# Expert results scattered to their tokens' rows, and a mixer's output products grouped by shape

## Chip, cores and metric

The kernel runs on one core of a Trainium2 chip. The metric is the device time in microseconds of one execution. Engine names are those of the profile: PE is TensorE, PEld its weight loads, DVE VectorE, ACT ScalarE, POOL GpSimd, SP SyncE.

## What is computed

A network of two layers over 512 tokens of width 1024, all float32. Each layer is a mixer followed by a mixture of 32 experts; a normalisation ends the network. The first mixer joins RWKV-7 and HGRN2 heads, the second gated delta-rule and mLSTM heads. The expert part, cut to what matters:

```python
g_idx = top_1(softmax(xt @ w_group))                    # one of 4 groups
f_val, f_idx = top_2(fine logits of the 8 experts of that group)
gate = p_top * softmax(f_val)                           # two gates for each token
hid = silu(xt @ w_gate[e]) * (xt @ w_up[e])             # D_MODEL 1024 -> D_EXPERT 256
y  += combine[:, e] * (hid @ w_down[e])                 # for the two experts of each token
```

So 512 tokens give 1024 pairs of token and expert in each layer.

## The kernel before

The program is a sequence of blocks, one after the other, each with its own instruction list for every engine: constants, first mixer, experts of layer 0, second mixer, experts of layer 1, final norm. In a block the engines are ordered by semaphores alone; within an engine's list the order is that of the code.

**Routing block** (in moe, L1395 to L1582). DVE picks the two experts of each token, PE ranks the tokens of each expert, and DVE computes the sorted slot of each pair. POOL scatters the 512 normalised token rows to slot order in DRAM, twice, by eight indirect DMAs (L1420). SP loads them back as eight tiles (L1406), PE transposes them (L1455) and DVE scales them into xs (L1572). While POOL scatters, DVE goes on: it makes the table of tail tiles (L1527 to L1553) and y_rows, the row at which each pair's result will lie (L1555 to L1566).

**Expert block** (L1585 to L1777). An expert works on a window of 64 slots that starts at its first pair. Experts 0 to 30 are unrolled; expert 31 and all overflow windows are the tail, a loop whose count is read from the table. The weights of an expert are three transfers of 1 MB (gate, up, down) into a ring of four places; the first four experts are loaded during the end of the mixer (L1329), and SP asks for expert e when expert e-4 has freed its place (L1607 to L1612). POOL copies the window (L1641), PE makes gate and up (L1658), transposes the product (L1663) and projects down (L1668); DVE copies the result into one of eight buffers (L1752); POOL stores it (L1635) as a plain DMA to a block of 64 rows in DRAM:

```python
def row_block(e):
    return rows[bass.ds(e * WIN, WIN), :].rearrange("s (h c) -> h s c", h=2)
```

A result is 128 partitions by 512 columns: the left half of each slot's row in partitions 0 to 63, the right half in 64 to 127. A block is stored whole, used slots or not; the used ones come first. The tail's result goes through DVE L1777 and is stored from ACT (L1728), which then waits for all stores and raises all_stored.

**Fetch block** (L1782 to L1808). POOL gathers the two result rows of each token by eight indirect DMAs (L1789), DVE adds them to h with their gates (L1797), ACT squares for the next norm (L225).

Rows of the result area that no block writes could be gathered, so the first mixer zeroes the spill rows by four DMAs of 1 MB from SP (L417), and DVE waits for them at L619.

**Output products of the first mixer** (hgrn, L1201 to L1217). For each of four chunks of 128 tokens PE makes, for each i of 4, two products over 64 rows (L1210, the state part, g = 0 and 1) and then two over 128 rows (L1214, the part within the chunk) into the same places of banks 4 and 5; each bank is done at i = 3. Each float32 product shows as two matmuls. Then come the state products (L1221), and ahead of a chunk's output products the weights of the next chunk (L1181).

Of the kernel before, what the change touches and what calls it, by code (L numbers as in the profile page):

```python
# [7 lines left out]
F32 = mybir.dt.float32  # L8
# [7 lines left out]
P = 128  # L16
D = 1024
# [12 lines left out]
TAILS = 1 + SLOTS // WIN  # L30
Y_BUFS = 8
BIG = 1e30
RING_END = RING * 3 * KD * DE
ZEROS = 4 * T
# [30 lines left out]
class Build:  # L65


    def __init__(self, nc, dram, out, ctx):
# [19 lines left out]
        self.y_rows = nc.dram_tensor("moe_y_rows", (WIN * (E + TAILS - 1), D), F32, kind="Internal").ap()  # L88
# [45 lines left out]
def constants(b):  # L134

    nc, d = b.nc, b.dram
    with ExitStack() as ctx:
# [68 lines left out]
        def _(dve):  # L206
            nc.vector.memset(rows[:, :, :], 0.0).then_inc(rows_zero, 1)
            nc.vector.memset(b.ring[:, RING_END - ZEROS:RING_END], 0.0)
# [170 lines left out]
def even_project(b, m):  # L379
# [13 lines left out]
    with nc.Block() as block:  # L393
# [6 lines left out]
        exps, zeroed, diagonal = b.sem("even_exps"), b.sem("even_zeroed"), b.sem("even_diagonal")  # L400
# [192 lines left out]
        def _(dve):  # L593
# [25 lines left out]
            dve.wait_ge(zeroed, 16 * (WIN * (TAILS - 1) * D // (P * ZEROS)))  # L619
# [392 lines left out]
def hgrn(b, m):  # L1012
# [24 lines left out]
    with nc.Block() as block:  # L1037
# [127 lines left out]
        def _(pe):  # L1165
# [35 lines left out]
            for c in range(NT):  # L1201
# [6 lines left out]
                for i in range(4):  # L1208
                    for g in range(2):
                        nc.tensor.matmul(b.bank[4 + g][:, 64 * i:64 * i + 64], QE[64 * g:64 * g + 64, i, P * c:P * c + P],  # L1210
                                         S[64 * g:64 * g + 64, i, :], start=True, stop=False)
                    for g in range(2):
                        h = 2 * i + g
                        last = nc.tensor.matmul(b.bank[4 + g][:, 64 * i:64 * i + 64], AT[:, c % 2, 4 * g + i, :],  # L1214
                                                m.I[:, c, 64 * h:64 * h + 64], start=False, stop=True)
                        if i == 3:
                            last.then_inc(o_made, 1)  # L1217
# [114 lines left out]
def moe(b, layer):  # L1332
# [10 lines left out]
    with ExitStack() as ctx:  # L1343
# [30 lines left out]
        x_rows, rows = b.x_rows, b.y_rows  # L1374
# [6 lines left out]
        slot_rows, y_rows = sb("slot_rows", 2 * NT, dt=U32), sb("y_rows", 2 * NT, dt=U32)  # L1381
# [13 lines left out]
        with nc.Block() as block:  # L1395
            ids, scored, turned_in, exps, ranked = (sem(n) for n in ("ids", "scored", "turned_in", "exps", "ranked"))
            chosen, e1 = sem("chosen"), sem("e1")
# [11 lines left out]
            def _(pool):  # L1409
                nc.gpsimd.iota(key[:, 0, :].bitcast(I32), [[-1, E]], base=E, channel_multiplier=0).then_inc(ids, 1)  # L1410
                nc.gpsimd.iota(key[:, 1, 0:8].bitcast(I32), [[WIN, 8]], base=WIN, channel_multiplier=0).then_inc(ids, 1)
                nc.gpsimd.iota(windows_int, [[1, E]], base=0, channel_multiplier=0).then_inc(ids, 1)
                nc.gpsimd.tensor_copy(before, b.before[:, :]).then_inc(masks, 1)
# [9 lines left out]
            def _(pe):  # L1423
# [23 lines left out]

                for n in range(8):
# [20 lines left out]
            def _(dve):  # L1469
# [9 lines left out]
                dve.wait_ge(ids, 3)  # L1479
# [59 lines left out]
                def over_tails(t):  # L1539
# [8 lines left out]
                                            table_f[:, START:START + TAILS], ALU.mult, ALU.add))  # L1548
                V.tensor_copy(table_f[:, START:START + 1], off[:, E - 1:E])
# [1002 lines left out]
```

## Time and profile before

| | us |
|---|---|
| median of 3 runs | 1573.62 (1571.77 to 1573.69) |
| the profiled execution | 1569.76 |
| its span | 1567.5 |
| PE busy, DVE busy, ACT busy, POOL busy | 1233.7, 534.7, 259.3, 137.9 |

The profiled execution is 3.9 us under the median, and 2.3 us of it lie outside the span. Busy shares are averages over stages with different limits: the mixers are long runs of matmuls, while the two expert stages (about 528 to 790 us and 1270 to 1534 us) load 192 blocks of weights of 1024 KB each.

### The profile page before, as it was taken

How to read it: one execution, taken by the hardware profiler on the slowest of the kernel's cores; microseconds unless marked ns; L12 is line 12 of the kernel's file. 1: busy time of each engine (PE TensorE's matmuls, PEld its weight loads, DVE VectorE, ACT ScalarE, POOL GpSimd, SP SyncE). 2: the span in 40 equal slices, each digit the busy share in tenths (PEclk: the TensorE clock that was granted, in tenths of full speed). 3: DMA queues.
4: the chain of work that ended last, by engine and by line, in shares of the span. 5: the costliest groups of instructions: out<-in, count | busy, mean ns of one | idle time of the engine just before them, and what ended most of it. 6: DMA issues, size and time to landing. Idle time of an engine off the chain costs nothing. (4 is left out here: it accounts for less than half of the span.)

```text
span 1567.5 us, 21378 instructions
## 1 busy us (share of the span) xinstructions
PE 1233.7 (79%) x9050; PEld 763.8 (49%) x9050; DVE 534.7 (34%) x1028; ACT 259.3 (17%) x436; POOL 137.9 (9%) x203
## 2 busy tenths in 40 slices
PE   5999999968793787777619999999788288677770
PEld 3445446967442664554414444546553166455550
DVE  2466533354416311111144325702631531111113
ACT  2432132131011000000023136012411100000001
POOL 0000000000002121111120000000000212111112
PEclk9999999985796899999959999999999699999995
DMA  6312230030073699999851211220316369999985
GB/s 256 108 54 81 81 81 2 2 108 2 33 290 109 243 400 402 403 402 401 325 180 71 80 54 54 68 80 1 108 64 258 120 247 402 402 403 401 402 309 180
DMA packets 128469, 300.40 MB, mean 192 GB/s; under 512 B 62159, under 2 KB 63286, under 8 KB 111478
## 3 DMA queue, kind: packets, MB, share of 16 engines
q1 hardware_dynamic: 90066, 265.24, 44.2%
q0 software_dynamic: 37472, 33.26, 6.6%
q8 instruction: 72, 1.18, 0.3%
q10 hardware_dynamic: 836, 0.54, 0.1%
q14 instruction: 23, 0.19, 0.0%
HBM read 264.97 MB, written 33.82 MB: 191 GB/s over the span
## 5 line engine op out<-in xcount | busy, mean ns | idle before, releaser
L1658 PE MATMUL psum<-ring,moe_spare 128*64 128x128 f32 x4096 | 270.4, 289 | 115.3 <-issue 91.6
L1658 PEld LDWEIGHTS psum<-ring,moe_spare 128*64 128x64 f32 x4096 | 242.5, 145 | 174.3 <-issue 136.4
L1977 PE MATMUL psum<-ring,w_odd 128*128 128x512 f32 x448 | 192.6, 592 | 0.0
L487 PE MATMUL psum<-ring,w_even 128*128 128x512 f32 x416 | 179.4, 592 | 1.6 <-PEq L234 1.0
L1977 PEld LDWEIGHTS psum<-ring,w_odd 128*128 128x128 f32 x448 | 85.0, 190 | 106.7 <-issue 106.7
L487 PEld LDWEIGHTS psum<-ring,w_even 128*128 128x128 f32 x416 | 78.9, 190 | 100.5 <-issue 99.7
L1668 PE MATMUL psum<-ring,moe_spare 128*64 128x512 f32 x512 | 120.9, 593 | 2.7 <-DVE moe_spare L1741 2.7
L1721 ACT ACTIVATE moe_spare<-psum 128x128 f32<-128x128 f32 x62 | 17.2, 278 | 460.8 <-PE psum L1658 460.8
L1741 DVE COPY moe_spare<-psum 128x128 f32<-128x128 f32 x64 | 18.6, 291 | 190.7 <-PE psum L1663 190.7
L1752 DVE COPY moe_hT<-psum 128x512 f32<-128x512 f32 x62 | 42.9, 691 | 90.8 <-PE psum L1668 90.8
L1738 DVE TENSOR_TENSOR moe_spare<-moe_spare,psum 128x128 f32<-128x128 f32 x64 | 18.5, 288 | 144.6 <-PE psum L1658 144.6
L1641 POOL COPY moe_spare<-moe_xs 128x512 f32 x62 | 38.2, 617 | 300.2 <-PE psum L1658 257.0
L1635 POOL DMA_DIRECT2D moe_y_rows<-moe_hT x62 | 49.8, 803 | 134.6 <-DVE moe_hT L1752 134.6
L1668 PEld LDWEIGHTS psum<-ring,moe_spare 128*64 128x64 f32 x512 | 34.6, 137 | 39.7 <-issue 39.0
L282 PE MATMUL psum<-ident,ring 128*128 128x128 f32 x64 | 14.7, 406 | 38.4 <-DVE ring L266 38.4
L1455 PE MATMUL psum<-ident,moe_hT 128*128 128x128 f32 x64 | 11.4, 351 | 40.9 <-DMA moe_hT<-moe_x_rows 40.8
L1410 POOL IOTA moe_xs<- 128x32 int32 x2 | 0.3, 156 | 425.5 <-POOLq L234 425.5
L1278 DVE TENSOR_TENSOR h<-h,psum 128x512 f32<-128x512 f32 x16 | 11.0, 688 | 73.9 <-PE psum L1268 73.9
L282 PEld LDWEIGHTS psum<-ident,ring 128*128 128x128 f32 x64 | 12.6, 219 | 41.5 <-DVE ring L266 41.5
L1455 PEld LDWEIGHTS psum<-ident,moe_hT 128*128 128x128 f32 x64 | 10.6, 210 | 41.5 <-DMA moe_hT<-moe_x_rows 41.5
L1268 PE MATMUL psum<-w_odd,Vo 128*128 128x512 f32 x64 | 28.1, 592 | 0.0
L1268 PE MATMUL psum<-w_even,F 128*128 128x512 f32 x64 | 28.1, 592 | 0.0
(509 smaller groups left out, 1495.9 us busy)
## 6 DMA issues: line engine op xcount, KB each, us to landing
ring<-in_moe_w_gate SPq DMA_DIRECT2D x64, 1024.0 KB, 24.7
ring<-in_moe_w_up SPq DMA_DIRECT2D x64, 1024.0 KB, 24.3
ring<-in_moe_w_down SPq DMA_DIRECT2D x64, 1024.0 KB, 23.7
w_odd<-in_od_w_in SPq DMA_DIRECT2D x8, 2048.0 KB, 8.2
moe_y_rows<-moe_hT POOLq DMA_DIRECT2D x62, 256.0 KB, 24.2
w_even<-in_ev_w_in SPq DMA_DIRECT2D x7, 2048.0 KB, 8.2
moe_y_rows<-ring SPq DMA_DIRECT2D x4, 1024.0 KB, 7.3
w_even<-in_ev_w_out SPq DMA_DIRECT2D x2, 2048.0 KB, 10.6
```

The source lines that it names most:

```text
L282: last = nc.tensor.transpose(b.bank[k % 4][:, P * i:P * i + P], by_k[:, i, k, :], b.ident[:, :])
L487: last = nc.tensor.matmul(bank, w[:, k, P * jj:P * jj + P], m.hT[:, k, :], start=(k == 0), stop=(k == KD - 1))
L1268: last = nc.tensor.matmul(b.bank[4 * n + i][:, :], y(k)[:, P * i:P * i + P], w[:, n, k, :], start=(k == 0), stop=(k == KD - 1))
L1455: last = nc.tensor.transpose(b.bank[2 + item % 6][:, P * q:P * q + P], staged[n].rearrange("p (q k) -> p k q", k=KD)[:, 4 * half + q, :], ...
L1635: pool.dma_start(row_block(e), y[e % Y_BUFS]).then_inc(stored[e % Y_BUFS], 16)
L1641: nc.gpsimd.tensor_copy(xw[e % 2], xs[:, :, bass.ds(at, WIN)]).then_inc(xw_ready, 1)
L1658: last = nc.tensor.matmul(bank[WIN * f:WIN * f + WIN, 0:P], x[:, k, :], w[:, k, P * f:P * f + P], start=(k == 0), stop=(k == KD - 1))
L1668: made = nc.tensor.matmul(in_y[WIN * half:WIN * half + WIN, :], hid_T[:, f, :], w_down[:, s, f, 512 * half:512 * half + 512], start=(f == ...
L1738: nc.vector.tensor_tensor(hid[:, :], silu, in_up[:, 0:P], ALU.mult).then_inc(ready, 1)
L1741: nc.vector.tensor_copy(hid_T[:, :, :], in_turned[:, 0:P].rearrange("p (f s) -> p f s", f=2)).then_inc(ready, 1)
L1752: nc.vector.tensor_copy(y[e % Y_BUFS], in_y).then_inc(y_ready, 1)
L1977: last = nc.tensor.matmul(bank, w[:, k, P * j:P * j + P], m.hT[:, k, :], start=(k == 0), stop=(k == KD - 1))
```

## The change

Results no longer go to blocks of rows but straight to a row for each pair: y_rows becomes 2048 half rows, and half h of token t's result for its choice w lies at row 1024 w + 2 t + h. The list dest holds, for each partition of each of 48 result tiles, that row, or a number past the bounds where the slot is unused; such a row is dropped by the bounds check. POOL makes three more iotas for it, DVE eleven more instructions in the chain behind slot_rows, one clamp in the table and five ahead of the chain, less two casts, and PE eight products of a slot selector with a tile selector. The store of an expert becomes an indirect DMA of POOL with dest as index. The tail's window copy and its store both move to POOL, in the order shown; DVE copies one column of dest first. The fetch becomes eight plain DMAs of SP. The zeroing of the spill rows goes. In the first mixer the eight 64-row products of a chunk come first, then the eight 128-row ones, bank by bank.

```diff
@@ expert results: where they go
-        self.y_rows = nc.dram_tensor("moe_y_rows", (WIN * (E + TAILS - 1), D), F32, kind="Internal").ap()
+        self.y_rows = nc.dram_tensor("moe_y_rows", (2 * Y_TOP, D // 2), F32, kind="Internal").ap()
...
-            def row_block(e):
-                return rows[bass.ds(e * WIN, WIN), :].rearrange("s (h c) -> h s c", h=2)
...
+                def scatter(result, to):
+                    return nc.gpsimd.indirect_dma_start(rows, bass.IndirectOffsetOnAxis(to, 0), result, None,
+                                                        bounds_check=2 * Y_TOP - 1, oob_is_err=False)
                 def store(e):
                     pool.wait_ge(y_ready, e + 1)
-                    pool.dma_start(row_block(e), y[e % Y_BUFS]).then_inc(stored[e % Y_BUFS], 16)
+                    scatter(y[e % Y_BUFS], dest[:, e:e + 1]).then_inc(stored[e % Y_BUFS], 16)
@@ the routing block: the list dest (DVE and PE)
+                pe.wait_ge(placed, 1)
+                for n in range(2 * NT):
+                    last = nc.tensor.matmul(b.bank[0][:, 256:256 + TILES], in_slot[:, n, :], in_tile[:, n, :],
+                                            start=(n == 0), stop=(n == 2 * NT - 1))
+                last.then_inc(inverted, 1)
...
-                    link(V.reduce_sum(slot1[:, :], key[:, :, :], AX.X))
-                    link(V.tensor_copy(y_rows[:, NT * which:NT * which + NT], slot1[:, :]))
+                    link(V.reduce_sum(position[:, NT * which:NT * which + NT], key[:, :, :], AX.X))
...
+                link(V.tensor_tensor(in_tile, rows_of(position[:, :], TILES), each(tile_from[:, :], TILES), ALU.is_ge))
+                link(V.reduce_sum(tile_of[:, :], in_tile, AX.X))
+                link(V.tensor_scalar(tile_of[:, :], tile_of[:, :], 1.0, float(WIN), ALU.subtract, ALU.mult))
+                link(V.tensor_tensor(position[:, :], position[:, :], tile_of[:, :], ALU.subtract))
+                link(V.tensor_tensor(in_tile, rows_of(tile_of[:, :], TILES), each(tile_from[:, :], TILES), ALU.is_equal))
+                link(V.tensor_tensor(in_tile, in_tile, rows_of(token_of[:, :], TILES), ALU.mult))
+                V.tensor_tensor(in_slot, rows_of(position[:, :], P), each(slot_ids, P), ALU.is_equal).then_inc(placed, 1)
+                dve.wait_ge(inverted, 1)
+                link(V.tensor_copy(dest_f[:, :], b.bank[0][:, 256:256 + TILES]))
+                link(V.tensor_scalar(none[:, :], dest_f[:, :], 0.0, float(4 * Y_TOP), ALU.is_equal, ALU.mult))
+                link(V.scalar_tensor_tensor(dest_f[:, :], dest_f[:, :], half_less_1[:, :], none[:, :], ALU.add, ALU.add))
+                link(V.tensor_copy(dest[:, :], dest_f[:, :]))
@@ the tail: its copy and its store, both on POOL; ScalarE's store and its waits are gone
+                tail_copy(look_up(pool, START, 0, SLOTS))
                 for e in range(LAST - 3, LAST):
                     store(e)
+                with pool.Fori(0, look_up(pool, TOTAL, 1, TAILS)) as t:
+                    pool.wait_ge(tail_y_ready, t + 2)
+                    pool.sem_inc(tail_seen, 1)
+                    scatter(tail_y, tail_dest[:, :]).then_inc(tail_stored, 16)
+                    at = look_up(pool, START + 1 + t, 0, SLOTS)
+                    pool.wait_ge(tail_up, t + 2)
+                    tail_copy(at)
+                    pool.wait_ge(tail_stored, 16 * t + 16)
+                    pool.sem_inc(tail_free, 1)
...
-                    dve.wait_ge(tail_stored, 16 * t + 16)
+                    dve.wait_ge(tail_free, t + 1)
+                    nc.vector.tensor_copy(tail_dest[:, :], dest[:, bass.ds(LAST + t, 1)]).then_inc(tail_to, 1)
+                    dve.wait_ge(tail_to, t + 1)
                     nc.vector.tensor_copy(tail_y, in_y).then_inc(tail_y_ready, 1)
@@ fetching the results
-            @block.gpsimd
-            def _(pool):
-                pool.wait_ge(all_stored, 1)
+            @block.sync
+            def _(sp):
+                by_choice = b.y_rows.rearrange("(w i p h) c -> w i p (h c)", w=2, i=NT, h=2)
+                sp.wait_ge(all_stored, 1)
...
-                        nc.gpsimd.indirect_dma_start(result[:, i, :], None, rows[:, :],
-                                                     bass.IndirectOffsetOnAxis(row, 0)).then_inc(fetched[i], 16)
+                        sp.dma_start(result[:, i, :], by_choice[which, i]).then_inc(fetched[i], 16)
@@ first mixer, output products of a chunk
                 for i in range(4):
                     for g in range(2):
                         nc.tensor.matmul(b.bank[4 + g][:, 64 * i:64 * i + 64], QE[64 * g:64 * g + 64, i, P * c:P * c + P],
-                                         S[64 * g:64 * g + 64, i, :], start=True, stop=False)
-                    for g in range(2):
+                                         S[64 * g:64 * g + 64, i, :], start=(i == 0), stop=False, skip_group_check=True)
+                for g in range(2):
+                    for i in range(4):
...
@@ first mixer, projections: the zeroing of the spill rows is gone
-            spill = b.y_rows[WIN * E:WIN * (E + TAILS - 1), :].rearrange("(p q r) n -> q p (r n)", p=P, r=ZEROS // D)
-            for q in range(spill.shape[0]):
-                sp.dma_start(spill[q], b.ring[:, RING_END - ZEROS:RING_END]).then_inc(zeroed, 16)
...
-            dve.wait_ge(zeroed, 16 * (WIN * (TAILS - 1) * D // (P * ZEROS)))
```

## Rows read from the trace of the kernel before

**Rows 1.** The page: GB/s moved in 40 equal slices of the span.
```profile
GB/s 256 108 54 81 81 81 2 2 108 2 33 290 109 243 400 402 403 402 401 325 180 71 80 54 54 68 80 1 108 64 258 120 247 402 402 403 401 402 309 180
```

**Rows 2.** DMA queues, 560 to 770 us: packets, MB, share of 16 engines.
```profile
q1 hardware_dynamic: 13735, 77.30, 91.1%
q0 software_dynamic: 13715, 6.94, 11.4%
...
moe_y_rows<-moe_hT POOLq DMA_DIRECT2D x25, 256.0 KB, 25.3
```

**Rows 3.** Timeline, early and late in layer 0's expert block: start, length.
```profile
537.61 0.62 POOL L1641 COPY moe_spare<-moe_xs 128x512 f32 x1 [3.28 <-PE psum L1658]
...
540.30 0.90 POOL L1635 DMA_DIRECT2D moe_y_rows<-moe_hT  x1 [2.07 <-DVE moe_hT L1752]
...
543.23 0.62 POOL L1641 COPY moe_spare<-moe_xs 128x512 f32 x1 [2.03 <-PE psum L1658]
...
767.10 1.97 PE L1658 MATMUL psum<-ring,moe_spare 128*64 128x128 f32 x32 [1.26 <-DMA ring<-in_moe_w_up]
```

**Rows 4.** DMA queues, 497 to 507 us: the scatter of token rows.
```profile
q0 software_dynamic: 848, 3.13, 79.9%
```

**Rows 5.** Source line 1420, the same scatters: issue length, time to landing.
```profile
L1420 POOL DMA_INDIRECT moe_x_rows<-moe_xn,moe_slot_rows x16: 959/966/1167, 496.8 to 1247.1; - x16
...
DMA to landing us min/median/max: 3.5/4.2/4.7
```

**Rows 6.** DMA queues, 776 to 780 us: expert stores alone.
```profile
q0 software_dynamic: 702, 0.30, 33.4%
```

**Rows 7.** DMA queues, 786 to 790 us: the tail's store alone.
```profile
q10 hardware_dynamic: 86, 0.17, 11.3%
```

**Rows 8.** Timeline of layer 0 from the tail's result to the last addition.
```profile
781.00 0.69 DVE L1777 COPY moe_spare<-psum 128x512 f32<-128x512 f32 x1 [2.30 <-PE psum L1668]
781.88 1.16 ACTq L1728 DMA_DIRECT2D moe_y_rows<-moe_spare  x1
790.94 1.04 POOL L1789 DMA_INDIRECT moe_xn<-moe_y_rows  x1 [15.20 <-PEq L1782]
...
807.50 1.28 DVE L1797 SCALAR_TENSOR_TENSOR h<-moe_hT,moe_gate,h 128x1024 f32<-128x1024 f32 x1
```

**Rows 9.** Timeline of the routing block, layer 0.
```profile
499.10 0.72 DVE L1544 TENSOR_REDUCE moe_table_f<-moe_xs 128x17 f32<-128x544 f32 x1
...
505.87 0.48 DVE L1567 MEMSET moe_xs<- 128x512 f32 x1 [0.17 <-DVE moe_y_rows L1566]
...
510.60 1.75 SPq L1406 DMA_DIRECT2D moe_hT<-moe_x_rows  x4
...
513.89 5.56 PE L1455 MATMUL psum<-ident,moe_hT 128*128 128x128 f32 x32 [20.03 <-DMA moe_hT<-moe_x_rows]
515.05 0.69 DVE L1572 TENSOR_TENSOR moe_xs<-psum,par 128x512 f32<-128x512 f32 x1 [8.70 <-PE psum L1455]
...
523.05 0.97 PEld L1455 LDWEIGHTS psum<-ident,moe_spare 128*128 128x128 f32 x8 [0.28 <-DMA moe_spare<-moe_x_rows]
```

**Rows 10.** Timeline, first mixer's output products at chunk 0.
```profile
358.45 0.69 PE L1210 MATMUL psum<-low,ring 64*128 64x64 f32 x4
...
365.11 1.12 PE L1221 MATMUL psum<-I,ring 128*64 128x64 f32 x16
```

**Rows 11.** Timeline, earlier groups of the same shapes in the first mixer.
```profile
280.54 1.04 PE L856 MATMUL psum<-rw_state,EA 64*128 64x64 f32 x16
...
281.50 2.00 PE L861 MATMUL psum<-ring,w_even 128*128 128x64 f32 x16
...
283.43 1.11 PE L868 MATMUL psum<-rw_state,ring 64*128 64x64 f32 x16
```

**Rows 12.** Two stretches by engine: 358 to 396 us, 280 to 290 us.
```profile
358.00:396.00 38.00, 36.07 (x426) 31.24 (x424) 16.81 (x21) 7.89 (x12) 0.00 (x0) 0.50 0.01 2
280.00:290.00 10.00, 9.78 (x143) 9.24 (x139) 2.63 (x5) 1.36 (x3) 0.00 (x0) 1.00 0.00 0
```

More of the change, by code:

```diff
@@ L30 @@
 TAILS = 1 + SLOTS // WIN
+TILES = E - 1 + TAILS
+Y_TOP = 2 * T
 Y_BUFS = 8
@@ L1373, in moe @@
         OFF, EXPERT, START, TOTAL = 0, E, E + TAILS, E + 2 * TAILS
-        x_rows, rows = b.x_rows, b.y_rows
+        x_rows, rows = b.x_rows, b.y_rows[:, :]
         silu, hid = spare[:, 0, 0:P], spare[:, 0, P:2 * P]
@@ L1477, in over_tiles @@
                     return t.rearrange("p (o e) -> p o e", o=1).broadcast_to([P, NT, n])
-                dve.wait_ge(ids, 3)
+                dve.wait_ge(ids, 6)
+                V.tensor_copy(token_of[:, :], ids_int[:, 0:2 * NT])
+                V.tensor_copy(tile_from[:, :], ids_int[:, 2 * NT:2 * NT + TILES])
+                V.tensor_copy(slot_ids, ids_int[:, 2 * NT + TILES:])
+                V.memset(half_less_1[0:64, :], -1.0)
+                V.memset(half_less_1[64:P, :], 0.0)
                 V.tensor_copy(windows[:, :], windows_int)
@@ L1590, in moe @@
                 sem(f"tail_{n}") for n in ("xw", "gate", "up", "silu", "hid", "turned", "hid_T", "low", "high", "y_ready"))
-            stored, tail_stored = [sem(f"stored{n}") for n in range(Y_BUFS)], sem("tail_stored")
-            all_stored = sem("all_stored")
+            stored, tail_stored, tail_free = [sem(f"stored{n}") for n in range(Y_BUFS)], sem("tail_stored"), sem("tail_free")
+            all_stored, tail_to, tail_seen = sem("all_stored"), sem("tail_to"), sem("tail_seen")
             in_gate, in_up, in_turned, in_y = b.bank[0:4]
@@ L1644, in _ @@
                 pool.wait_ge(up_made, LAST - 1)
-                with pool.Fori(0, look_up(pool, TOTAL, 1, TAILS)) as t:
-                    at = look_up(pool, START + t, 0, SLOTS)
-                    pool.wait_ge(tail_up, t + 1)
-                    nc.gpsimd.tensor_copy(xw[LAST % 2], xs[:, :, bass.ds(at, WIN)]).then_inc(tail_xw, 1)
+                tail_copy(look_up(pool, START, 0, SLOTS))
                 for e in range(LAST - 3, LAST):
                     store(e)
+                with pool.Fori(0, look_up(pool, TOTAL, 1, TAILS)) as t:
[7 more added lines that the diff above has]
+                    pool.sem_inc(tail_free, 1)
+                for n in range(Y_BUFS):
+                    pool.wait_ge(stored[n], 16 * len(range(n, LAST, Y_BUFS)))
+                pool.sem_inc(all_stored, 1)
             @block.tensor
@@ L1722, in _ @@
                 act.wait_ge(hid_ready, LAST)
-                tails = look_up(act, TOTAL, 1, TAILS)
-                with act.Fori(0, tails) as t:
+                with act.Fori(0, look_up(act, TOTAL, 1, TAILS)) as t:
                     act.wait_ge(tail_gate, t + 1)
                     nc.scalar.activation(silu, in_gate[:, 0:P], ACT.Silu).then_inc(tail_silu, 1)
-                    act.wait_ge(tail_y_ready, t + 2)
-                    act.dma_start(row_block(t + LAST), tail_y).then_inc(tail_stored, 16)
-                for n in range(Y_BUFS):
-                    act.wait_ge(stored[n], 16 * len(range(n, LAST, Y_BUFS)))
-                act.wait_ge(tail_stored, 16 * tails + 16)
-                act.sem_inc(all_stored, 1)
             @block.vector
@@ L1763, in _ @@
                 take_y(LAST - 1)
-                dve.sem_inc(tail_stored, 16)
+                dve.sem_inc(tail_free, 1)
                 dve.wait_ge(y_ready, LAST)
```

34 lines of the change are left out of this document (25 added, 9 removed).

## The prediction

> **What bounds the kernel now.** I read the page first. Its row of GB/s [rows 1] shows two plateaus of 400 to 403 GB/s, and both are expert blocks. The DMA queues of the middle of one of them [rows 2] tell what fills it: the weight loads (q1) take 91.1% of the 16 engines and POOL's stores (q0) 11.4%, together 102.5%, so nothing is left. The timeline agrees: as late as 767.10 PE starts its second projection when a transfer of w_up has landed [rows 3]. So this stage lasts as long as its DMA work, and removing DMA work shortens it even where no instruction waits for a store. At its end PE, DVE, the last store and the fetch follow one another [rows 8]. The first mixer is bound otherwise: between 358 and 396 us PE is busy for 36.07 of 38 us, at a granted clock of 0.50 [rows 12], the 1.2 GHz level.
>
> **Stores in the loop.** Scaled to a total of 100%, q0 takes 11.1% of 210 us, 23.3 us; its 6.94 MB are 26.5 stores of 0.262 MB, so a store costs 0.88 us of all 16 engines [rows 2]. It is cut up: 13715 packets are 517 for each store. The loads take 186.7 us for 77.30 MB, 7.60 us for an expert's 3.15 MB. An expert thus costs 8.48 us.
>
> The new store names 128 half rows of 2 KB. The trace has no such store. The scatter of token rows is an indirect DMA too: 848 packets, of which I take 765 for its 4 KB rows (3.13 MB) and the other 83 for semaphore writes, in 79.9% of 10 us on 16 engines, 127.8 engine-us [rows 4]. The small packets cost about 0.03 each (33.4% of 4 us for 702 of them, [rows 6]), which leaves 0.164 for 4 KB and 0.082 for 2 KB. The tail's store, in packets of 2 KB, gives 0.084 [rows 7]: 11.3% of 4 us over 86. I use 0.084.
>
> ACT's tail store stands once in a layer (that of layer 0 in [rows 8]), so there is one tail pass, and 32 windows hold 2048 slots for 1024 pairs: half of all rows are unused. If they cost nothing, a store carries 64 rows: spread evenly, 4 rows and a semaphore packet for each engine, 0.37 us. But used slots come first in each half, so an engine that serves the front partitions gets more. That is a bound between 4 rows and all 8 of its share. Routing of the reference's inputs gives 22 to 41 pairs an expert in layer 0 and 16 to 49 in layer 1, so even narrow bands of partitions are unequal but seldom full. I take 5.5 rows, nearer the even end: 0.49 us. Saved: 0.88 - 0.49 = 0.39 us a store. About 27 stores are served before the last loads that PE waits for, so 10.5 us a layer, **21.0 us** in all. The bounds are 0.51 us (even, 27.6 us) and 0.18 us (all 8 rows, 0.70 us, 9.8 us).
>
> How partitions are split is told by the Trainium skill, "DMA: Bandwidth & Descriptors", section "The descriptor swizzle": an engine serves four neighbouring partitions and the four that lie 32 further. By that rule and the counts above the busiest engine would carry 5.5 rows; no row here shows whether an indirect DMA follows it.
>
> POOL's own time stays covered. A scatter takes 0.96 to 1.17 us to issue [rows 5] against 0.90 now, and 2.0 us lie between the end of a store and the next window copy even where PE is the bound [rows 3].
>
> **The tail's store.** From ACT's issue at 781.88 to the first gather at 790.94 are 9.06 us [rows 8]. Most of it is the transfer: 11.3% of 16 engines [rows 7] is two engines, since the block's outer dimension is 2, and 130 packets of 0.084 on two engines are 5.5 us. The new one runs over 16. Landing takes 3.5 to 4.7 us for four times the bytes used here [rows 5]; I take 3.5. To it come 0.3 for DVE's copy of the column and its semaphore, 0.3 for POOL's wait, 1.5 from the last packet to the first fetch as now and 0.5 for leaving POOL's loop, 6.1 in all. Saved 3.0 a layer, **6.0 us** (bounds 2 and 8). In front of it stand POOL's stores of experts 28 to 30, which now end long before. The copy of the next window (0.62 us) runs beside the flight.
>
> **The fetch.** Now 790.94 to the last addition's end at 808.78, 17.84 us [rows 8]. Eight plain loads of the same size by SP stand in the routing block: first issue at 510.60, first tile used at 513.89, eighth at 523.05, 12.45 us after the issue [rows 9]. Then two additions of 1.28 and their gap, 15.1. Saved 2.7 a layer, **5.4 us** (bounds 3 and 7).
>
> **The output products.** Sixteen 64-row and sixteen 128-row matmuls take from 358.45 to 365.11, 6.66 us [rows 10], in eight alternating groups. The same shapes in groups of 16 stand at 280.54 and 281.50, the next group at 283.43: 2.89 us [rows 11], but at a clock of 1.00 [rows 12]. At 0.50 that is 5.8. Saved 0.88 a chunk, **3.5 us** (bounds 1.5 and 5). DVE, 16.81 us busy of 38 [rows 12], doesn't take over, and everything behind it starts as much earlier.
>
> **The list of rows.** DVE's chain now ends at 505.7, then a memset; PE's transposes start at 513.89 and DVE's scaling at 515.05 [rows 9]. To be fitted in: four instructions over 384 elements (0.55 each, from 0.72 for 544), one over 1024 (1.3) and two small ones, to 509.6. PE's 16 matmuls of a 128-row shape take 2.00 at full clock [rows 11], 4.0 at half, to 513.7. Then four small instructions and the memset, 1.4, to 515.1. All hidden behind the scatter and the loads, with nothing to spare; if that cover is short, up to 1.5 us a layer. The three iotas, five conversions and the clamp lie beside PE's scores or POOL's scatters. I take **0**. Zeroing the spill rows costs nothing now (its four DMAs run beside projections that wait for no load), nor does its absence.
>
> **Sum.** 21.0 + 6.0 + 5.4 + 3.5 = 35.9 us. The profiled execution, 1569.8, would become 1533.9. The median stands 3.9 us higher: 1573.6 - 35.9 = **1538 us**.
>
> **Rivals.**
> 1. Unused rows are not dropped from the engines' work, or one engine has its 8 rows in nearly every store. For it: nothing in the trace shows an out-of-bounds row; against it: dropping is what the bounds check is asked for. The loop saves 9.8 instead of 21.0: 1549 us.
> 2. The rows fall evenly on the engines: 27.6 us in the loop, 1531 us.
> 3. The denser groups bring PE to the upper clock in the first mixer. Such groups of 16 run at 1.00 around 285 us [rows 12], while this stretch never leaves 0.50 although PE is busy for 95% of it. The stretch of 38 us would lose about 12 instead of 3.5: 1529 us.
> 4. The store's share of the engines is not what holds the loads back, and the loop gains nothing: 1559 us. Against it stands the total of 102.5% [rows 2].
> 5. Slower: POOL's descriptor work becomes the bound. It stands behind the window copy: copy at 537.61, store at 540.30 [rows 3], so a cycle is 2.7 us plus the scatter. It passes the new 8.09 us an expert at a scatter of 5.4 us, and from 6.1 us it eats all that is saved (35.9 over 54 experts). At 7 us: 54 x 1.6 = 86 us lost against 36 saved, 1624 us. Against it: 0.97 us for the same number of rows [rows 5]; for it only that the bounds check is new.
>
> **How the numbers follow.** The forecast as it stands 0.45; rivals 1 to 5 in order 0.17, 0.15, 0.12, 0.06, 0.03; 0.02 for anything else. The range 1523 to 1556 holds the forecast and rivals 1 to 3 with the bounds of the small terms; rivals 4 and 5 stay out. Within 0.2% (3 us) is about what a measurement of this kernel can't tell from no change. All cases but the fifth and part of the rest are faster by more: faster 0.94, same 0.02, slower 0.04.
>
> **What would show it.** In the loop: q0's share falls from 11.4% to about 5%, its packets from 517 a store to about 80 (144 if nothing is dropped), the period of an expert from 8.5 to 8.1 us, and the time to landing from 25.3 us to under 6. The span of both expert blocks falls by 16 us each. The gap from the tail's result to the first fetch falls to 6 us. The output products of a chunk take 5.8 us at 0.50. PE's transposes still start within 0.3 us of the first tile's landing. Wrong would be: an unchanged packet count, one in which loads still end at the old rate, a scatter of over 3 us on POOL, or a clock of 1.00 around 370 us.

## The result, and the profile after

The changed kernel takes **1520.85 us** (median of four, 1518.11 to 1526.32) beside 1572.69 for the kernel before: ratio 0.9675, 95% interval 0.9645 to 0.9706. Five more executions, taken later, gave 1515.13 to 1519.50; the median of all nine is 1518.1. The forecast was 1538, with a range down to 1523: right in direction, too small by some 17 us.

The profiled execution is the longest of the nine, 1526.3 us with a span of 1524.6, so its profile shows a loss of 42.9 us of span, not of 52. What it lacks turns out to be a matter of PE's clock (third run below).

DMA queues of the changed kernel in the middle of the first expert block, 540 to 740 us (packets, MB, share of 16 engines), beside [rows 2]:

```profile
DMA packets 16334, 83.19 MB, mean 416 GB/s; under 512 B 2488, under 2 KB 2488, under 8 KB 9890
## 3 DMA queue, kind: packets, MB, share of 16 engines
q1 hardware_dynamic: 14156, 79.38, 96.6%
q0 software_dynamic: 2160, 3.54, 4.8%
...
```

Divide q1's bytes by the time and by an expert's 3.146 MB: 79.38 MB in 200 us is an expert every 7.93 us. The same division gives 8.55 us for [rows 2] (77.30 MB in 210 us). The queues still add up to more than 100%, so the block is still bound by them, and 0.62 us an expert went out of it, not 0.39. A store is now 3.54 MB / 28 = 0.126 MB: half of 0.262, so unused rows are dropped. (q0 is POOL's queue, q1 the one that SP issues the weight loads on.)

The end of the first layer's block, beside [rows 8], and a little of the second layer's:

```profile
762.67 0.15 DVE L1823 COPY moe_tail_dest<-moe_dest 128x1 uint32 x1 [2.31 <-PE psum L1721]
762.86 0.69 DVE L1825 COPY moe_spare<-psum 128x512 f32<-128x512 f32 x1
764.41 0.98 POOL L1671 DMA_INDIRECT moe_y_rows<-moe_spare,moe_tail_dest  x1 [6.03 <-DVE moe_spare L1825]
765.37 0.64 POOL L1679 COPY moe_spare<-moe_xs 128x512 f32 x1
770.66 0.34 SPq L1837 DMA_DIRECT2D moe_xn<-moe_y_rows  x1
...
775.63 1.28 DVE L1844 SCALAR_TENSOR_TENSOR h<-moe_xn,moe_gate,h 128x1024 f32<-128x1024 f32 x1 [12.08 <-DMA moe_hT<-moe_y_rows]
...
784.78 1.28 DVE L1844 SCALAR_TENSOR_TENSOR h<-moe_hT,moe_gate,h 128x1024 f32<-128x1024 f32 x1
...
1486.46 0.69 DVE L1825 COPY moe_spare<-psum 128x512 f32<-128x512 f32 x1
...
1493.90 0.34 SPq L1837 DMA_DIRECT2D moe_xn<-moe_y_rows  x1
```

From DVE's copy of the tail's result to the first load are 7.80 us (9.94 before, by [rows 8]), in the second layer 7.44 (9.78 before). From the first load to the last addition's end are 15.40 us (17.84 before).

The routing block, beside [rows 9]:

```profile
506.82 3.65 PE L1460 MATMUL psum<-moe_xs 128*128 128x48 f32 x16 [15.76 <-DVE moe_xs L1601]
...
507.80 1.75 SPq L1413 DMA_DIRECT2D moe_hT<-moe_x_rows  x4
...
511.26 1.97 PE L1471 MATMUL psum<-ident,moe_hT 128*128 128x128 f32 x8 [0.79 <-DMA moe_hT<-moe_x_rows]
511.27 0.19 DVE L1606 CAST moe_dest<-moe_dest_f 128x48 uint32<-128x48 f32 x1
511.63 0.48 DVE L1607 MEMSET moe_xs<- 128x512 f32 x1 [0.17 <-DVE moe_dest L1606]
512.42 0.69 DVE L1612 TENSOR_TENSOR moe_xs<-psum,par 128x512 f32<-128x512 f32 x1 [0.30 <-PE psum L1471]
```

PE's inversion ends at 510.47, its transposes wait for the first tile, and DVE's first scaling waits for PE: the list of rows is just hidden. From the block's first iota to the first expert's copy the first layer takes 46.1 us before and 46.0 after.

Last, PE's timeline at the output products of one chunk, beside [rows 10], and the stretch of [rows 12] in this profile (stretch, length, busy time of PE, PE's weight loads, DVE, ACT and POOL, granted clock, DMA share, GB/s):

```profile
361.46 1.97 PE L1205 MATMUL psum<-low,ring 64*128 64x64 f32 x16
363.36 3.67 PE L1210 MATMUL psum<-I,ring 128*128 128x64 f32 x16
366.96 1.12 PE L1216 MATMUL psum<-I,ring 128*64 128x64 f32 x16
...
370.33 1.97 PE L1205 MATMUL psum<-low,ring 64*128 64x64 f32 x16
```
```profile
358.00:396.00 38.00, 34.78 (x535) 32.78 (x536) 18.14 (x23) 8.29 (x12) 0.00 (x0) 0.50 0.01 2
```

The products take 5.50 us instead of 6.66, and a chunk 8.87 instead of 10.02, at the same clock of 0.50.

### The profile page after: what moved, and what is told of

Read it like the earlier page. It is cut to its first block and busy times, and to the rows that moved or that the text cites. A ratio compares the mean times of both kernels' runs of the same rounds, so it can differ in the third digit from the quotient of the medians.

```text
span 1524.6 us, 21542 instructions
## 1 busy us (share of the span) xinstructions
PE 1229.1 (81%) x9082; PEld 764.1 (50%) x9082; DVE 543.2 (36%) x1059; ACT 259.2 (17%) x436; POOL 136.6 (9%) x197
## 5 line engine op out<-in xcount | busy, mean ns | idle before, releaser
L1711 PE MATMUL psum<-ring,moe_spare 128*64 128x128 f32 x4096 | 263.9, 284 | 93.2 <-issue 75.5
L1711 PEld LDWEIGHTS psum<-ring,moe_spare 128*64 128x64 f32 x4096 | 237.3, 143 | 150.8 <-issue 118.3
L1671 POOL DMA_INDIRECT moe_y_rows<-moe_hT,moe_dest x62 | 60.9, 981 | 164.3 <-DVE moe_hT L1798 164.3
L1798 DVE COPY moe_hT<-psum 128x512 f32<-128x512 f32 x62 | 42.9, 692 | 90.1 <-PE psum L1721 90.1
L1721 PEld LDWEIGHTS psum<-ring,moe_spare 128*64 128x64 f32 x512 | 34.6, 137 | 39.7 <-issue 39.0
L1460 PE MATMUL psum<-moe_xs 128*128 128x48 f32 x32 | 7.3, 415 | 31.7 <-DVE moe_xs L1601 31.7
L480 PE MATMUL psum<-w_even,ring 128*128 128x512 f32 x64 | 27.6, 592 | 0.0
## 6 DMA issues: line engine op xcount, KB each, us to landing
w_even<-in_ev_w_out SPq DMA_DIRECT2D x2, 2048.0 KB, 10.9
```

Source lines behind the costliest of these rows:

```text
L480: last = nc.tensor.matmul(bank, m.hT[:, k, P * j:P * j + P], w[:, k, :], start=(k == 0), stop=(k == KD - 1))
L1671: return nc.gpsimd.indirect_dma_start(rows, bass.IndirectOffsetOnAxis(to, 0), result, None, bounds_check=2 * Y_TOP - 1, oob_is_err=False)
L1711: last = nc.tensor.matmul(bank[WIN * f:WIN * f + WIN, 0:P], x[:, k, :], w[:, k, P * f:P * f + P], start=(k == 0), stop=(k == KD - 1))
L1721: made = nc.tensor.matmul(in_y[WIN * half:WIN * half + WIN, :], hid_T[:, f, :], w_down[:, s, f, 512 * half:512 * half + 512], start=(f == ...
L1798: nc.vector.tensor_copy(y[e % Y_BUFS], in_y).then_inc(y_ready, 1)
```

## The experiments

Twelve runs. Periods are of an expert in the loop, from q1's bytes as above. "The nine executions of after" have the median 1518.1.

**1. The order of the products alone.** The kernel before with the diff's hunk at L1210 and nothing else.

> The kernel before with nothing changed but the order of the output products of the first mixer. The forecast's step: a chunk's products take 5.8 us instead of 6.66, four chunks give 3.5 us, so 0.998 of the time before. The profile after reads otherwise: products of a chunk 5.50 us, a chunk's period 8.87 us instead of 10.02, so 4.6 us, 0.997. If the stretch came to the upper clock it would lose about 12 us, 0.992. If nothing of it reaches the end, 1.000.

Measured: 1559.65 us beside 1572.06, ratio 0.9935 (0.9911 to 0.9958). That is 12.4 us, far more than the products can save at one clock, while its profiled execution took 1567.4 us, 4.6 less than the median before. Its seven executions fall into two groups: 1567.4 and 1570.1 us, with mean granted clocks of 0.906 and 0.904, and five from 1557.3 to 1562.2 us, with 0.913 to 0.915. So the edit seems to have two parts, one that is always there and one that the profiled execution did not get.

**2. The products' order taken back.** The kernel after with the old, alternating loop.

```
-                    for g in range(2):
-                        nc.tensor.matmul(... QE ..., start=(i == 0), ...)
-                for g in range(2):
-                    for i in range(4):
-                        last = nc.tensor.matmul(... AT ...)
+                    for g in range(2):
+                        nc.tensor.matmul(... QE ..., start=True, stop=False)
+                    for g in range(2):
+                        last = nc.tensor.matmul(... AT ...)
```

> The kernel after with the output products of the first mixer in the old, alternating order. The same edit on the kernel before gave 12 us by the medians, while its profiled execution, in which the clock stayed at 0.50 in that stretch, gave 4.6 us. Theory A (it is the products' time alone and the rest of the 12 us was chance): 1525.5 us. Theory B (in most executions the grouped products also let the clock rise to 1.00 for a part of the stretch, which the alternating ones never do): 1532 us, and the profile shows 0.50 from 351 to 409 us without a break.

(The 351 to 409 us here and in the next expectation count from the recorder's start, 10.9 us ahead of the span's; on the profile's scale they are 340 to 398.) Measured: 1531.78 us (0.9752, 0.9733 to 0.9771), the time of theory B. The order of 32 matmuls a chunk is worth 12 to 14 us. But the profile does not show 0.50 without a break, as theory B had it:

```profile
379.77 0.44 PE L1205 MATMUL psum<-low,ring 64*128 64x64 f32 x4
380.14 0.66 PE L1209 MATMUL psum<-I,ring 128*128 128x64 f32 x4
```
```profile
378.00:388.00 10.00, 8.97 (x158) 7.81 (x141) 6.86 (x10) 3.17 (x5) 0.00 (x0) 0.67 0.01 2
```

For about a third of these 10 us the alternating products ran at the upper clock too (0.44 and 0.66 us where the others of this profile take 0.69 and 1.11). "Never" was too strong: in the alternating order the rise was short.

**3. The kernel after once more**, for a second profile.

> The kernel after, once more, for a second profile of it and more times. In its first profile the clock stayed at 0.50 through the stretch of the output products, and that execution, 1526.3 us, was the longest of four. Five of the six kernels with grouped products since then show a part of that stretch at 1.00, and their next step starts 8 to 10 us sooner. If the clock's rise belongs to the grouped order, this profile shows it too and the time lies at 1517 to 1523 us; if the first profile is the rule and the variants differ by something else, it shows 0.50 from 351 to 409 us again and the profiled execution takes about 1526 us.

Measured: 1517.01 us (0.9653, 0.9629 to 0.9677), profiled execution 1517.0. PE at the products of the second of the four chunks and the start of the third's (in the first profile 370.33 is the second's start):

```profile
367.45 1.18 PE L1205 MATMUL psum<-low,ring 64*128 64x64 f32 x16
368.56 2.00 PE L1210 MATMUL psum<-I,ring 128*128 128x64 f32 x16
370.49 0.69 PE L1216 MATMUL psum<-I,ring 128*64 128x64 f32 x16
371.11 1.66 PE L1176 MATMUL psum<-ring 64*32 64x32 f32 x112
372.69 1.11 PE L1205 MATMUL psum<-low,ring 64*128 64x64 f32 x16
```
```profile
368.00:378.00 10.00, 8.90 (x213) 8.34 (x212) 8.58 (x12) 4.96 (x7) 0.00 (x0) 0.99 0.01 2
```

The same groups of 16 take 2.00 us where they took 3.67, and the clock of this stretch is 0.99 where the first profile of the same program has 0.50. Its routing block starts at 468.8 instead of 478.9 us.

**4. Groups half as long.** The kernel after with heads 0 to 3 first (64-row, then 128-row products), then heads 4 to 7.

> The kernel after with the output products of a chunk in two halves: the 64-row and then the 128-row products of heads 0 to 3, then those of heads 4 to 7, so that groups are half as long and the kind of product changes three times where it changed once (seven pairs of changes in the kernel before). If each change between the two kinds costs the same, a chunk's products take about 5.7 us at 0.50 (5.50 with one change, 6.66 with fifteen: 0.08 a change). If only the longest groups bring the clock to 1.00, the clock stays at 0.50 and the time is about 1530 us, as with the old order; if it comes here as well, 1521 to 1523 us.

(The kernel before changes kind seven times a chunk, not fifteen: eight groups.) Measured: 1518.65 us (0.9666, 0.9641 to 0.9691), no different from after. A chunk's products at 0.50 take 5.89 us with three changes of kind, beside 5.50 with one and 6.66 with seven: 0.19 us a change each time, so the price is per change. The clock rose here too. The stretch from 358 to 396 us in all fourteen profiles, by its mean granted clock:

| Order of the products | Profiles, clock | Routing block starts at, us |
|---|---|---|
| alternating (before, 2, and the seventh run below) | 0.50, 0.54, 0.50 | 481.7, 480.3, 483.7 |
| grouped (after, 1) | 0.50, 0.50 | 478.9, 477.8 |
| grouped (the nine others) | 0.68 seven times, 0.72, 0.63 | 467.9 to 471.3 |

The last column shows what reaches the next stage: a few us from the order at one clock, and some 9 us more where the clock rose.

**5. All rows written.** The kernel after, in which an unused slot's halves go to rows of their own behind the results.

```
-link(V.tensor_scalar(none[:, :], dest_f[:, :], 0.0, float(4 * Y_TOP), ALU.is_equal, ALU.mult))
+link(V.tensor_scalar(none[:, :], dest_f[:, :], 0.0, None, ALU.is_equal))
+link(V.tensor_tensor(none[:, :], none[:, :], waste[:, :], ALU.mult))
```

> The kernel after, but every unused slot's two half rows are written as well, each to a row of its own behind the results, so every store carries 128 half rows instead of 64 on the average. Theory A (the cost of a store follows its bytes, evenly over the engines): a store goes from 0.34 to about 0.68 us, its packets from 77 to about 144, and the loop loses 0.34 x 27 x 2 = 18 us against after, 1539 us. Theory B (the busiest engine already has nearly its full share when half the rows are dropped): the loop loses 0 to 5 us, 1521 to 1526 us. Theory C (small packets, not bytes, made the stores of before dear): 128 half rows cost 0.34 us and little more, as B.

Measured: 1531.18 us (0.9746, 0.9725 to 0.9766), 13.1 above the nine executions of after: between theory A (1539) and theories B and C (up to 1526). Its queues from 540 to 735 us:

```profile
DMA packets 15267, 81.46 MB, mean 418 GB/s; under 512 B 1544, under 2 KB 1544, under 8 KB 9132
...
q1 hardware_dynamic: 13250, 74.65, 93.0%
q0 software_dynamic: 2000, 6.56, 8.3%
```

The period is 8.22 us, so theory A had the mechanism right and the step too large (0.34 us a store, measured 0.29 beside 7.93). The bytes of a store doubled, the packets did not: 2000 for 25 stores are 80, beside 77 in after. The transfer records tell why. A store is cut into 64 packets for 64 neighbouring pairs of partitions, and 16 for the semaphore. A pair with both rows used leaves 4096 bytes, with one 2052, with none 8 (median 9 ns). So a dropped row costs next to nothing, but the packet count does not show it. Both layers' blocks, from the first expert's copy to the tail's result, take 245.5 us, beside 239.0 in after (means of two layers; with run 3's profile) and 254.1 before (with run 1's). So dropping is worth 6.5 us a layer, and a store of all rows in the new form saves 8.7 beside the old one.

**6. One row, then all rows.** In the second layer only:

```
+if layer == 1:
+    link(V.memset(dest_f[:, 0:15], float(32 * Y_TOP)))
+    link(V.tensor_copy(dest_f[0:1, 0:15], waste[0:1, 0:15]))
+    link(V.tensor_copy(dest_f[:, 15:E - 1], waste[:, 15:E - 1]))
```

> The kernel after with the stores of the second layer's loop changed: those of experts 0 to 14 write one half row each (the rest dropped), those of experts 15 to 30 all 128. The second layer's results are thus left out of the output. It gives the period of an expert at both ends of a store's size in one execution. By theory A the period is 7.5 us in the first part (the loads alone) and 8.2 us in the second, against 7.9 us in the kernel after: two equal steps. If the busiest engine sets the cost, the step from one row to the real 64 is larger (0.45 to 0.7 us) than that from 64 to 128. If a store has a fixed cost that bytes don't show, the first part stays above 7.6 us.

Queues from 1270 to 1350 us (one row a store), then from 1380 to 1460 (all rows):

```profile
q1 hardware_dynamic: 5848, 32.80, 100.7%
q0 software_dynamic: 947, 0.03, 0.8%
```
```profile
q1 hardware_dynamic: 5423, 30.62, 93.0%
q0 software_dynamic: 800, 2.62, 8.2%
```

Periods 7.67 and 8.22 us, with 7.93 for the real half between them: steps of 0.26 and 0.29, nearly equal, as theory A has it. The store with one row still costs 0.8% of 80 us over 12 stores, 0.05 us, which leaves 7.62 for the loads alone. So a store costs 0.93 us before, 0.60 with all rows scattered, 0.31 after.

**7. The store before, with 128 rows ahead.** The kernel before, in its second layer:

```
+if layer == 1:
+    return rows.rearrange("r (h c) -> (r h) c", h=2)[bass.ds(e * 2 * WIN, 2 * WIN), :]
 return rows[bass.ds(e * WIN, WIN), :].rearrange("s (h c) -> h s c", h=2)
```

> The kernel before, in its second layer alone: the store of a window names 128 half rows that follow one another, instead of 2 x 64 that are apart; still a plain (direct) store of all rows. The rows that the second layer fetches are thus other rows. In before a store leaves 448 packets of 8 bytes beside its 64 of 4096 bytes; with all rows scattered it leaves none and the period is 8.22 us instead of 8.55. Theory A (the 8 byte packets come from the outer dimension of 2 in the destination): they go, and the second layer's period becomes 8.2 us with the first layer's at 8.55. Theory B (they belong to a direct store on POOL's queue whatever its shape): both layers stay at 8.55 us. For ACT's store of the tail, which ran on 2 engines: with 128 rows ahead the gap from the tail's result to the fetch falls from 9.8 to about 5 us if the outer dimension decides how many engines serve it, and stays otherwise.

Queues of the second layer, 1290 to 1480 us, with the stores' time to landing, then ACT's tail store and the fetch behind it:

```profile
q1 hardware_dynamic: 12846, 72.13, 92.5%
q0 software_dynamic: 2000, 6.56, 8.6%
```
```profile
moe_y_rows<-moe_hT POOLq DMA_DIRECT2D x25, 256.0 KB, 6.6
```
```profile
1523.37 0.69 DVE L1779 COPY moe_spare<-psum 128x512 f32<-128x512 f32 x1 [2.30 <-PE psum L1670]
1524.27 0.39 ACTq L1730 DMA_DIRECT2D moe_y_rows<-moe_spare  x1
1527.42 1.01 POOL L1791 DMA_INDIRECT moe_xn<-moe_y_rows  x1 [10.29 <-PEq L1784]
```

Theory A. The period is 8.29 us beside 8.55 in its unchanged first layer, the 448 small packets of a store are gone (80 packets again), landing falls from 25.4 us in this layer of before to 6.6, and the tail's gap from 9.78 to 4.05 us. The block takes 244.4 us, beside 254.7 in this layer of before. No scatter was needed for that: the form of the destination made the old store dear. The 448 small packets took 9.7 ns each in the mean, 0.27 us of 16 engines, which is the period's 0.26. The old store's records fit two engines at work: 64 packets of 4096 bytes and 448 of 8 are 32 for each of 16 engines, two with data and fourteen with nothing to carry. By the Trainium skill, "DMA: Bandwidth & Descriptors", section "Why a DMA increments its semaphore by 16 and not by 1", the number of engines follows from the slowest dimension, and a transfer issued by POOL that gets few takes neighbouring engines in turn. Landing and packet count agree; which engines they were, no record here shows.

**8. The front half, then every second partition.** In the second layer experts 0 to 14 write the 64 rows of partitions 0 to 63, experts 15 to 30 those of the even partitions.

```
+link(V.tensor_tensor(dest_f[:, 0:15], waste[:, 0:15], upper[:, :].broadcast_to([P, 15]), ALU.add))
+link(V.tensor_tensor(dest_f[:, 15:E - 1], waste[:, 15:E - 1], odd[:, :].broadcast_to([P, E - 16]), ALU.add))
```

> The kernel after with the stores of the second layer's loop changed: those of experts 0 to 14 write the 64 half rows of the front 64 partitions, those of experts 15 to 30 the 64 half rows of the even partitions; the second layer's results are left out of the output. Both parts carry as many bytes as the kernel after does on the average. If a partition belongs to an engine whether or not its row is dropped, the front 64 partitions put 8 rows on half of the engines, 0.7 us a store, and the even partitions 4 on each, 0.37 us: periods of about 8.2 and 7.9 us. If the rows that are left are dealt out anew, or the loads fill the gaps of the idle engines, both parts have the same period, 7.9 us.

Queues from 1270 to 1360 us (front half), then from 1385 to 1460 (even partitions):

```profile
q1 hardware_dynamic: 6367, 35.82, 96.7%
q0 software_dynamic: 975, 1.61, 4.7%
```
```profile
q1 hardware_dynamic: 5325, 29.80, 96.7%
q0 software_dynamic: 734, 1.21, 4.3%
```

Periods 7.90 and 7.92 us: the same. Where the rows lie does not matter to the loop. By the rule that the prediction cites from the Trainium skill ("DMA: Bandwidth & Descriptors", section "The descriptor swizzle") the front half would fill 8 engines with 8 rows each, 0.70 us a store if the fullest engine set the pace; the measurement decides against that price. The transfer records agree with the rule itself all the same. A store of the front half has 32 packets of 4096 bytes, and in none of the 11 such stores are more than 8 of them under way at once. In ten expert blocks of after and of runs 2, 3, 4, 9 and 11 stand 28 stores that also have 32 packets with data, spread as the routing has it, and in 27 of them 9 to 14 are under way at once. So the front half does look crowded on half of the engines, and the period does not feel it. That the loads fill the other half meanwhile is the reading that is left; no record names a packet's engine.

**9. The fetch by gathers.** The kernel after with eight indirect gathers by POOL from the same rows.

> The kernel after with the old way to fetch: eight indirect gathers by POOL, of the same rows of the same table, in place of eight plain loads by SP. If the kind of the transfer was what the fetch paid for, it takes 17.8 us again instead of 15.4 in both layers and the kernel 4.8 us more than after (1526 us). If the order of the rows in memory helped and not the kind, it stays near 15.4 us and 1521 us.

Measured: 1522.55 us (0.9686, 0.9662 to 0.9709), 4.4 above the nine executions. The fetch takes 17.32 and 17.84 us again, and starts 0.7 us later after the tail's result (8.52 and 8.13). So the fetch's gain is that of the plain loads.

**10. Long rows.** The kernel after with the down weights as `"(p j) n -> p j n"` and the gate and up columns taken as `"p (c f) -> p f c"`, a wait of its own for each load of the fetch, and POOL's eight waits moved ahead of the tail.

> A version meant to beat both: the kernel after with three edits. First, the hidden columns are paired so that a partition's two rows of the down weights lie side by side: the load then has 128 rows of 8192 bytes instead of 256 of 4096. In the loop of after a 4096 byte packet takes 162 ns and an 8192 byte one 314 to 315, so an expert's load falls by 128 x 9.5 / 16 = 76 ns, 4 us over 54 experts, if nothing else binds. Against it: the gate and up matmuls then read every second column; if that slows them from 61 ns to 80 or more, PE becomes the bound (32 products of 64 rows more in each half) and the loop gets longer. Second, POOL's eight waits for the loop's stores stand before the tail's, not behind. Third, the first addition of a tile waits for its own load alone. The last two are worth about 1 us a layer. Sum: 1515 us if all hold, 1519 if the long rows give nothing.

Measured: 1512.83 us (0.9629, 0.9610 to 0.9648), 5.3 less than after and 2 under the sum that was expected. The down loads are all in 8192 byte packets now (314 ns each), the period is 7.87 us (77.98 MB in 195), and a gate or up matmul keeps its spacing: the second column costs PE nothing (mean 282 ns, 280 in after). The fetch falls to 14.0 us in both layers. POOL's waits gave nothing in the first layer and 0.3 us in the second.

**11. The fetch issued ahead of the block's end.** In after the last packet of the tail's scatter ends at 766.43 us and the first load stands at 770.66. The sequencers' records of the block's end, from 760 to 772 us (count, shortest/median/longest in ns, first and last start):

```profile
L1625 DVEq DRAIN  x1: 534/534/534, 763.1 to 763.1; - x1
L1625 POOLq DRAIN  x1: 2681/2681/2681, 767.7 to 767.7; - x1
L1625 SPq EVENT_SEMAPHORE  x1: 17/17/17, 770.6 to 770.6; - x1
```

The same record of the kernel before, from 770 to 792 us:

```profile
L1585 POOLq DRAIN  x1: 10552/10552/10552, 774.9 to 774.9; - x1
...
L1585 ACTq DRAIN  x1: 14/14/14, 789.9 to 789.9; - x1
```

POOL stood in a drain of 10.55 us there, but that was over at 785.5, while ACT waited for the tail's transfer until 789.9. (A drain is the instruction DRAIN at the end of an engine's part of a block.) The change made POOL the engine that waits for the tail's transfer, so its drain now starts last and nothing covers it. The edit moves the eight loads of SP, unchanged, to the end of SP's part of the experts' block.

> The kernel after with one edit: SP issues the eight loads of the fetch inside the experts' block, as soon as it is told that all is stored, instead of in the next block. In after POOL knows at 767.62 that all is stored, then stands in a drain at the end of its block from 767.73 to 770.41, and the next block, with the fetch, starts at 770.66. Theory A (that drain is what the fetch waits for): the first load is issued at about 767.7, so the gap from the tail's result to it falls from 7.81 and 7.44 us to 4.9 and 4.5, the first addition follows the first load at the same distance as now, and the kernel loses 5.8 us: 1512 to 1515 us beside 1517 to 1521. Theory B (the drain waits for the same transfers that the fetch needs, or the fetch's loads are served no sooner): the distance from the first load to the first addition grows by what the gap loses, and the time stays.

Measured: 1511.14 us (0.9611, 0.9593 to 0.9629), 7.0 less than after.

```profile
755.42 0.69 DVE L1832 COPY moe_spare<-psum 128x512 f32<-128x512 f32 x1
756.97 0.98 POOL L1678 DMA_INDIRECT moe_y_rows<-moe_spare,moe_tail_dest  x1 [6.03 <-DVE moe_spare L1832]
757.93 0.64 POOL L1686 COPY moe_spare<-moe_xs 128x512 f32 x1
760.25 0.34 SPq L1672 DMA_DIRECT2D moe_xn<-moe_y_rows  x1
```

The gap is 4.83 us, in the second layer 4.48, and the first addition follows the first load at 5.3 us (5.0 in after). Theory A, 1 us under its range.

**12. Long rows and the early fetch.**

> The version with long rows (1512.8 us) with the same edit: the loads of the fetch issued ahead of the block's end. If the two gains add, 1507 us; if the fetch is bound by something else by now, 1511 to 1513 us.

Measured: 1507.91 us (0.9588, 0.9566 to 0.9609), the fastest: 10.2 less than after. The gap and the fetch together take 20.4 and 19.1 us, beside 21.9 and 21.2 in the tenth run, so 1.5 and 2.1 us of the early fetch's 3 us a layer are kept. By the medians it is 4.9 of 7.0 us: the gains add in the main, not in full.

## Why the prediction was wrong

| Term | Forecast | Measured | From |
|---|---|---|---|
| stores in the loop | 21.0 | 30.4 | blocks 254.1 to 238.95 us, two layers |
| tail's store | 6.0 | 4.5 | gaps 9.94 and 9.78 to 7.80 and 7.44 |
| fetch | 5.4 | 4.0 | 17.85 to 15.83, two layers |
| output products | 3.5 | 4.6 | a chunk's period, 10.02 to 8.87 |
| clock in the first mixer | 0 (rival 3) | about 8.4 | 13.0, the mean of runs 1 and 2, less 4.6 |
| list of rows | 0 | 0 | 46.1 and 46.0 us |
| sum | 35.9 | 51.9 | |

The clock's row is a difference of medians, not a reading of one trace. Without it the sum is 43.5 us, and the two first profiles, in neither of which the clock rose in that stretch, differ by 42.9 us of span. Two steps failed, the price of the new store in the loop (9.4 us short) and the clock (8.4 us); with either one right the time would have stayed inside the range.

**Stores in the loop, mis-sized.** Three of its four numbers held: 7.60 us for the loads (7.62), 0.88 for the old store (0.93), and half the rows dropped. The fourth, 0.49 us for the new store, came from "I take 5.5 rows", the load of the busiest engine. It is 0.31, close to the even share of 0.37. The share of rows was counted rightly; the step from it to a time, that the fullest engine sets the price, failed. Run 8 shows that a crowd on few engines has no price in this loop, and run 6 that the price goes by the sum of the work. The bound at the other end failed too: with all 128 rows written the store costs 0.60, not 0.70, and the block is 8.7 us shorter than before, so even that case would have saved more than the 9.8 us for two layers that rival 1 gave it. One reason is that two rows go as one packet of 4096 bytes in 0.160 us, not as two of 0.084: 64 of these and 16 of 9 ns are 0.65 us on 16 engines. The "0.03 each" for small packets was misread as well: the 702 packets of [rows 6] hold 72 of 4096 bytes, and the small ones took 9 ns.

**Output products, right mechanism, small.** 5.50 us a chunk, 5.8 forecast. The comparison group at full clock took 2.89; 0.19 us for each change of kind at 0.50 is the better unit.

**The clock, left out of the sum.** The forecast kept the stretch at 0.50; rival 3 had 0.12 and was set against the forecast as if only one could hold. It holds in nine of eleven profiles of the grouped order, for 10 us or more of the stretch, and it is worth more than the edit it rides on. Its price, 12 us with the products' own gain, came out at 13.0, and "a clock of 1.00 around 370 us" was rightly among the signs of being wrong. That it comes with the order is shown by the medians of runs 1 and 2 (12.4 and 13.7 us) and by the table of fourteen profiles. In the alternating order one profile of three shows a short rise in the stretch (run 2), and one of 39 executions of before timed beside these runs, 1564.8 us at a mean clock of 0.914, may have had a longer one. Why it comes is not shown. The prediction had a row without a reason in hand, PE busy for 95% of the stretch at a clock of 0.50 [rows 12], and gave too little weight to its moving. The Trainium skill, "TensorE: Matmul & The Clock Gate", section "Part 1: The HAM clock gate (the "warmup" mystery)", says that the number of slow matmuls varies between runs of one kernel; the two profiles of after, 0.50 and 0.68, agree.

**The tail's store.** The saving was 2.1 and 2.3 us, not 3.0. The transfer itself was faster than assumed (0.47 us from its first packet to its last, 765.96 to 766.43). What was left out is POOL's drain of 2.68 us, listed nowhere in the change: from the last packet to the first load are 4.23 us, for which the sum had 1.5 and 0.5.

**The fetch.** 2.0 us a layer for 2.7. After the first tile DVE's eight additions of 1.28 us fill 10.4 of the 15.4 us, so the loads' speed counts mostly up to the first one; the sum took the eighth tile's arrival for the bound.

**The list of rows, and rivals 1, 4 and 5.** Costed at nothing, and nothing it is. The zeroing was costed at nothing too: of the two grouped profiles without a rise the one that still zeroes (run 1) reaches its routing block at 477.8 us, the one that does not (after) at 478.9. Rival 1 fell by the bytes of a store, rival 4 by the period, rival 5 by POOL's 0.98 us for a scatter.

**The signatures.** "About 80 packets (144 if nothing is dropped)" was no test: it is 80 either way, and bytes decide. Landing fell to 6.8, not below 6.

**The range.** What rivals 2 and 3 stood for came true together. Put into the sum jointly (27.6 for 21.0 in the loop, 12 for 3.5 in the mixer) they give 35.9 + 6.6 + 8.5 = 51.0, and 1573.6 - 51.0 = 1522.6; the lower end of 1523 took them one at a time.

## What to carry to other kernels

Price a transfer by the bytes and packets that it puts on all engines together, and look at the outer dimension of its destination before its indices: here the form alone (128 rows ahead) was worth at least as much as dropping half the rows (0.26 us an expert beside 0.29, 10.3 us beside 6.5 by the blocks). When an engine becomes the last to finish a block, its drain becomes visible; let the next block's loads be issued before it. And where two rivals do not exclude each other, put their sum into the range.

## What the hardware showed that was not expected

- An indirect store takes neighbouring partitions in pairs: 4096 bytes, 2052 or 8 for two, one or no kept row, so its packet count is 80 whatever is dropped.
- Of the 32 packets of a store from the front 64 partitions at most 8 were under way at once, of as many packets spread by the routing up to 14, and the loop's period was the same.
- The 8192 byte packet costs 314 ns and two of 4096 cost 324, and longer rows saved 0.06 us an expert.
- POOL's drain took 2.68 us behind its last scatter and 10.55 us behind the old direct stores.
- One program had its clock at 0.50 through a stretch in one execution and at 0.99 for 10 us of it in another, 10 us apart by the next stage.
